# A hybrid decoder block on eight cores: a token split, stream and memory layout for each core

### What does this kernel compute?

```python
u = rms_norm(h, g_mix); z = u @ w_in                   # 1024 -> 512 lru | 512 gate | 512 pool
xc = causal_dwconv(z_lru, w_conv_lru, b_conv_lru)      # 4 taps
r, i = sigmoid(xc @ w_a + b_a), sigmoid(xc @ w_x + b_x)  # block-diagonal, 8 heads
a = exp(-8 * r * softplus(-lam))
lru = associative_scan(a, sqrt(1 - a * a) * i * xc)    # over all tokens before
y = concat([lru * gelu(z_gate), pool(z_pool)])         # windows of 2, 4, 8, 16 tokens
h = h + y @ w_out
up = causal_dwconv(rms_norm(h, g_ffn) @ w_up)          # 1024 -> 6144, 3 taps
h = h + (gelu(up_gate) * up_val) @ w_down              # 3072 -> 1024
h = h + sigmoid(rms_norm(h, g_ple) @ w_ple_gate + b) * (p @ w_ple_proj)
return rms_norm(h, g_final)
```

### What was edited?

Each of the eight cores gets its own shape (`Shape(cores, own, chunk, chunks, rows)`) and so its own program, chosen by a tree of three branches in place of one. `ORDER`, the order of the cores along the sequence, becomes 0, 4, 2, 6, 7, 3, 5, 1. Programs with two chunks are new: they load the own columns and two of the panels at other places and leave out what belongs to chunk 2. The big weight buffers are laid out for each program by its own sizes instead of by the largest; the raw ring of panels gets one shared place ahead of them.

| core | own before | stream before | own after | stream after |
|---|---|---|---|---|
| 0, 4 | 280 | 3 x 384 | 290 | 2 x 312 |
| 2 | 232 | 4 x 512 | 282 | 3 x 300 |
| 6 | 232 | 4 x 512 | 274 | 3 x 384 |
| 7 | 232 | 4 x 512 | 264 | 4 x 360 |
| 3 | 232 | 4 x 512 | 250 | 4 x 416 |
| 5 | 280 | 3 x 384 | 226 | 4 x 472 |
| 1 | 280 | 3 x 384 | 172 | 4 x 512 |

```diff
--- before.py
+++ after.py
@@ -50,8 +50,10 @@
     rows: int
 
 
-SHAPES = (Shape((0, 1, 4, 5), 280, 384, 3, 3),
-          Shape((2, 3, 6, 7), 232, 512, 4, 4))
+SHAPES = (Shape((0,), 290, 312, 2, 3), Shape((4,), 290, 312, 2, 3),
+          Shape((2,), 282, 300, 3, 3), Shape((6,), 274, 384, 3, 3),
+          Shape((7,), 264, 360, 4, 3), Shape((3,), 250, 416, 4, 4),
+          Shape((5,), 226, 472, 4, 4), Shape((1,), 172, 512, 4, 4))
 assert sum(len(s.cores) * s.own for s in SHAPES) == SEQ
 ORDER = [core for s in SHAPES for core in s.cores]
 OWNED = {core: s.own for s in SHAPES for core in s.cores}
@@ -193,19 +195,15 @@
             return ctx.enter_context(nc.semaphore(name))
 
 
-        most = OWN_MOST + HALO
         par = shared("par", [P, NPAR])
         tiny = shared("tiny", [P, 40 + 4 * CHUNKS_MOST * 4])
         eps_t = tiny[:, 16:17]
         at += 32
         whi_at, wlo_at = room(RING * PANEL * 4), room(RING * PANEL * 4)
         opening = shared("opening", [P, DT + DT * 2 * MOST], F32, whi_at - DT * 4)
+        raw_at = room(RAW_RING * PANEL * 4)
+        warm = shared("warm", [P, MOST], F32R, raw_at + (RAW_RING - 1) * PANEL * 4)
         x0, x1 = room(2 * DT * MOST * 4), room(2 * DT * MOST * 4)
-        w0 = room(max(2 * DT * LRU * 4, 2 * FT * OWN_MOST * 4 + aligned(GROUPS * most * 4) + aligned(PLE_TILES * OWN_MOST * 4)
-                      + P * 4 + DT * most * 4 - 2 * DT * MOST * 4))
-        w_end = at
-        warm = shared("warm", [P, MOST], F32R, w0 + 2 * DT * LRU * 4)
-        assert w0 + 2 * DT * LRU * 4 + MOST * 4 <= w_end
         ps = ctx.enter_context(nc.psum_tensor("ps", [P, 8, BANK], F32))
 
         par_in, gw_in, p_in, h_in = sem("par_in"), sem("gw_in"), sem("p_in"), sem("h_in")
@@ -274,8 +272,8 @@
             def place(name, shape_, dt=F32, offset=None):
                 return shared(f"{name}{number}", shape_, dt, offset)
 
-            bias_seg = place("bias_seg", [P, GROUPS * BEGUN])
-            rstd = [place(f"rstd{i}", [P, CHUNK]) for i in range(2)]
+            w0 = at
+            at += 2 * DT * LRU * 4
 
 
 
@@ -284,8 +282,10 @@
             xlo = [place(f"xlo{i}", [P, DT, CHUNK], F32R, o + DT * CHUNK * 4) for i, o in enumerate((x0, x1))]
             wl_hi = place("wl_hi", [P, DT, LRU], F32R, w0)
             wl_lo = place("wl_lo", [P, DT, LRU], F32R, w0 + DT * LRU * 4)
-
             tile = WIN * 4
+            after_f = max(x1 + 2 * FT * OWN * 4, w0 + 4 * PANEL * 4)
+            w_end = max(w0 + 2 * DT * LRU * 4, after_f + aligned(GROUPS * tile) + aligned(PLE_TILES * OWN * 4) + P * 4 + DT * tile)
+            at = w_end
             Yhi = place("Yhi", [P, DT, WIN], F32R, x0)
             zp_at = x0 + aligned(DT * tile)
             ZPS = place("ZPS", [P, GROUPS, WINP], F32, zp_at)
...
@@ -341,7 +343,7 @@
             assert 12 * CHUNK * 4 <= 6 * D * 4
             OUT = place("OUT", [P, DT, OWN], F32, x1)
 
-            raw = [place(f"raw{i}", [P, PANEL]) for i in range(RAW_RING)]
+            raw = [place(f"raw{i}", [P, PANEL], F32, raw_at + i * PANEL * 4) for i in range(RAW_RING)]
             R, I, S = ([[place(f"{n}{s}{p}", [P, 2, CHUNK], F32, (whi_at, r_at)[s] + (2 * i + p) * 2 * CHUNK * 4)
                          for p in range(PAIRS)] for s in range(2)] for i, n in enumerate(("R", "I", "S")))
             whi = [place(f"whi{i}", [P, PANEL], F32R, whi_at + i * PANEL * 4) for i in range(RING)]
...
@@ -471,6 +473,9 @@
 
                 def whole_panel(n):
                     sync.dma_start(whole[n][:], wpan[n]).then_inc(whole_in[n], 16)
+
+                def own_columns():
+                    sync.dma_start(xs[:].rearrange("p a b -> p (a b)"), x_own[:, 0:DT * WINP]).then_inc(xs_in, 16)
 
                 for i in range(PIECES):
                     x_piece(1, i)
@@ -485,11 +490,16 @@
                     for i in range(PIECES):
                         x_piece(t, i)
                     if t == 2:
-                        sync.dma_start(xs[:].rearrange("p a b -> p (a b)"), x_own[:, 0:DT * WINP]).then_inc(xs_in, 16)
+                        own_columns()
                         whole_panel(AT["pp", 0])
                         whole_panel(AT["pool",])
+                if CHUNKS == 2:
+                    own_columns()
 
                 sync.wait_ge(pe_step, STEP["L", LAST - 1, GROUPS - 1])
+                if CHUNKS == 2:
+                    whole_panel(AT["pp", 0])
+                    whole_panel(AT["pool",])
                 for n in range(AT["pp", 0]):
                     whole_panel(n)
                 for n in range(NATIVE, NATIVE + RAW_RING):
@@ -827,7 +837,8 @@
                 def last_conv_begun(p):
 
                     act.wait_ge(z_ready, PAIRS * LAST + p + 1)
-                    act.wait_ge(gated, PAIRS * (LAST - 2) + p + 1)
+                    if LAST >= 2:
+                        act.wait_ge(gated, PAIRS * (LAST - 2) + p + 1)
                     for j in range(2):
                         m = 2 * p + j
                         for s, (begin, end) in enumerate(CUT[LAST]):
@@ -843,7 +854,7 @@
                         act.wait_ge(state_kept, PAIRS * (t - 2) + p + 1)
                     elif slot_of(t):
 
-                        act.wait_ge(row_squared, (2 + p) * ROWS if t else CHUNKS * ROWS)
+                        act.wait_ge(row_squared, CHUNKS * ROWS)
                     for j in range(2):
                         a.activation(R[slot_of(t)][p][:, j, :], ps[:, bank_of(t, j), 0:CHUNK], ACT.Sigmoid, bias=col("b_a", 2 * p + j)
                                      ).then_inc(tanh_done, 1)
@@ -889,7 +900,7 @@
                 row_roots(1)
                 act.wait_ge(sp_done, 1)
                 for t in range(1, CHUNKS):
-                    if t == 1:
+                    if t == 1 and CHUNKS > 2:
                         row_squares(2, 0, 2)
                     rstd_out(t)
                     if t + 1 < CHUNKS:
...
@@ -1474,14 +1485,15 @@
 
         programs = [group(number, shape) for number, shape in enumerate(SHAPES)]
 
-        assert SHAPES[0].cores == (0, 1, 4, 5) and SHAPES[1].cores == (2, 3, 6, 7)
-
-        def by_core(eng, who, which, arg):
-
-            with eng.If(who % 4 < 2):
-                programs[0][which](arg)
+        def by_core(eng, who, which, arg, first=0, n=CORES):
+
+            if n == 1:
+                programs[next(k for k, s in enumerate(SHAPES) if first in s.cores)][which](arg)
+                return
+            with eng.If(who < first + n // 2):
+                by_core(eng, who, which, arg, first, n // 2)
             with eng.Else():
-                programs[1][which](arg)
+                by_core(eng, who, which, arg, first + n // 2, n // 2)
 
         block = ctx.enter_context(nc.Block())
 
```

### What did one profiled run look like?

How to read it: one execution, slowest core, us unless ns; L and a number is a source line. 1 busy time by engine, 2 the same in 40 slices (tenths; PEclk the granted TensorE clock), 3 DMA queues, 4 the chain that set the end, 5 groups by cost and what they waited for, 6 DMA issues and landing times.

```text
span 435.0 us, 7072 instructions; the slowest of 8 cores (422.2 to 435.0 us)
## 1 busy us (share of the span) xinstructions
PE 420.9 (97%) x2779; PEld 382.1 (88%) x2779; DVE 335.2 (77%) x534; ACT 281.8 (65%) x438; POOL 32.2 (7%) x48
## 2 busy tenths in 40 slices
PE   5999899999999999999999999999999999999993
PEld 4888666878667799999999999999999999999992
DVE  2583878999956999886999887988878767755544
ACT  2557799979449596567766665656666456554742
POOL 0000723223000000000000000000000000010000
PEclk8899999898899888999998998989889899999998
DMA  5999899009907740044477666555656688884002
GB/s 162 270 338 323 264 331 316 5 2 261 316 12 205 190 141 0 2 140 122 126 195 203 185 194 185 168 171 172 187 186 185 173 221 252 257 228 139 2 2 87
DMA packets 20775, 75.25 MB, mean 173 GB/s; under 512 B 2304, under 2 KB 3072, under 8 KB 20736
## 3 DMA queue, kind: packets, MB, share of 16 engines
q1 hardware_dynamic: 20736, 74.73, 57.0%
HBM read 73.77 MB, written 0.95 MB: 172 GB/s over the span
## 4 chain that ended last, share of the span: by engine, by line
PE 92%; DVE 3%; issue 2%; ACT 1%; DVEq 1%
PE ps L525 75%; PE ps L634 7%; PE ps L569 6%; PE ps L650 2%; DVE xlo L1259 1%; DVE X L1167 1%; PE ps L758 1%; DVEq L1526 1%; PE ps L576 0%; PE ps L666 0%; DVE OUT L1470 0%; PE ps L579 0%; PE ps L582 0%; PE ps L556 0%; ACT R L848 0%
## 5 line engine op out<-in xcount | busy, mean ns | idle before, releaser
L525 PE MATMUL ps<-Ulo,whi 128*128 128x234 f32 (+1 forms) x416 | 119.1, 286 | 0.0
L525 PE MATMUL ps<-Uhi,whi 128*128 128x234 f32 (+1 forms) x416 | 119.0, 286 | 0.0
L525 PE MATMUL ps<-Uhi,wlo 128*128 128x234 f32 (+1 forms) x416 | 118.5, 285 | 0.0
L1110 DVE TENSOR_TENSOR wlo<-raw,whi 128x1024 fp32r<-128x1024 f32 x76 | 90.8, 1222 | 21.7 <-ACT whi L777 21.7
L777 ACT ACTIVATE whi<-raw 128x1024 fp32r<-128x1024 f32 x76 | 78.8, 1051 | 23.0 <-PE ps L525 20.2
L525 PEld LDWEIGHTS ps<-Ulo,whi 128*128 128x128 f32 x416 | 84.7, 204 | 0.0
L525 PEld LDWEIGHTS ps<-Uhi,wlo 128*128 128x128 f32 x416 | 84.7, 204 | 0.0
L525 PEld LDWEIGHTS ps<-Uhi,whi 128*128 128x128 f32 x416 | 84.5, 203 | 0.0
L525 PE MATMUL ps<-Fhi,wlo 128*128 128x232 f32 x192 | 53.7, 280 | 0.0
L525 PE MATMUL ps<-Flo,whi 128*128 128x232 f32 x192 | 53.6, 279 | 0.0
L525 PE MATMUL ps<-Fhi,whi 128*128 128x232 f32 x192 | 53.6, 279 | 0.0
(11 more groups left out here) (160 smaller groups left out, 729.4 us busy)
## 6 DMA issues: line engine op xcount, KB each, us to landing
raw<-panels SPq DMA_DIRECT2D x80, 512.0 KB, 5.2
whole<-panels SPq DMA_DIRECT2D x19, 512.0 KB, 9.7
xraw<-x_chunks SPq DMA_DIRECT2D x12, 512.0 KB, 11.1
rows_r<-x_rows SPq DMA_DIRECT2D x8, 512.0 KB, 18.8
opening<-first SPq DMA_DIRECT2D x7, 512.0 KB, 8.5
rows<-x_rows SPq DMA_DIRECT2D x6, 512.0 KB, 16.4
raw<-x_rows SPq DMA_DIRECT2D x2, 512.0 KB, 18.1
xs<-x_own SPq DMA_DIRECT2D x1, 1000.0 KB, 13.5
```

The lines of the kernel that those rows point to most:

```text
L525: mm = pe.matmul(out, w, x, start=first and i == 0, stop=last and i == 2)
L1110: v.tensor_tensor(low(n)[:], raw[slot(n)][:], f32(high(n)[:]), ALU.subtract).then_inc(panel_lo, 1)
```

### What were the times without the change?

| | us |
|---|---|
| time, median of 3 runs | 422.16 |
| profiled execution, its slowest core (core 2) | 435.0 |
| spans of cores 0, 1, 4, 5 (280 own, stream 1152) | 425.6, 422.2, 429.8, 430.7 |
| spans of cores 2, 3, 6, 7 (232 own, stream 2048) | 435.0, 434.9, 429.7, 429.8 |
| busy on core 2: TensorE, VectorE, ScalarE, GpSimd | 420.9, 335.2, 281.8, 32.2 |

### What happened to the run time?

The edit cost 2.8% of the run time.

The changed kernel takes 435.74 us, the median of 4 executions (433.25 to 436.05), against 422.64 us of the kernel before: a ratio of 1.028, with a 95% interval of 1.0226 to 1.0335. (The two medians alone divide to 1.031; a ratio with an interval is taken here from the single executions, and not from the medians.) It is slower, where 417.5 us were forecast.

The account below looks back on a forecast made before the run. TensorE was taken to bound the kernel, the slowest core setting the time: stream savings and added own tokens put cores 3 and 7 near 429 us against 435.0, about 1.2% less, hence 417.5 us, range 409 to 424 us.

Parts of the forecast that it names:

- The step that failed: On every core: TensorE's matmuls follow almost without a gap, so time is matmul count times width; the slowest core counts.
- Core 7, -34 us of stream and +26 to +32 us of own tokens, together -2 to -8: Core 7's stream and own-token stages against its own 429.8 us: the saving outweighs the added work, landing near 429 us.
- the own term: Core 7's added own tokens, 2112 split matmuls plus unsplit projections: 0.8 to 1.0 us a token, +26 to +32 us.
- Core 3, with 18 own tokens more and 384 stream tokens less, -4 to -8 us: Core 3: +14 to +18 us own and -21.6 us stream against 435 us of its old kind, landing near 429 us.
- Cores 0 and 4, with two chunks, about -20 us: Two-chunk cores: losing 528 stream tokens for 10 own ones saves about 20 us; they don't set the end.
- Core 1, with 172 own tokens, some -45 us: Core 1's own-token stage: it loses 60 own tokens, some 45 us, and does not set the end.
- The strongest way to the other side: Cores 0 and 4 find panels not landed or split, core 7's own term is the full 1.0 us: about 427 us.
- Core 7 beside cores 4 and 5: Core 7 estimated instead from cores 4 and 5, which have the same span at 280 tokens: +2 to +5 us.
- The level: Slowest core: near 429 us against 435.0 us on the earlier profile page, about 1.2% less; 417.5 us was predicted.

### Why was the prediction wrong?

**The main cause.** Every engine of a core reaches its program through a tree of three branches, where one branch stood before. Behind a taken branch ScalarE and SyncE of core 7, which takes all three, stood for 3.2 to 6.5 us, and TensorE of that core stood for 16.0 us before its first product, which came at 22.8 us (9.5 before); the second chunk of data was issued at 36.3 us (12.4 before). With the tree alone put on the kernel before, the time rose to 436.34 us, a ratio of 1.0289, against 1.028 for the whole change; with the tree of the changed kernel turned round, so that core 7 takes none, the ratio was 0.9993.

**The step that failed** is the one that took a core's time as its number of matmuls times their width. It priced the work in the programs and gave the way to them nothing, and so the forecast put core 7 at 429 us beside 435 us of before. Measured is a step from 418.3 to 434.0 us, and the tree alone, on the old split, takes core 7 to 434.9 us, +16.6.

The Trainium skill tells of such stalls in "Runtime: NRT & Kernel Launch", section "Instruction fetch mechanics": instructions are fetched ahead strictly in sequence, and a taken branch whose target is outside the two pages held must wait for a fetch of the target page by DMA. The traces agree as far as they reach: 3.2 to 6.5 us behind each branch that core 7 takes, and up to 7.9 us where data traffic was heavy. What fills these gaps they don't show. In "Advanced Engine Details and Errata", section "Control Flow Timing", it puts a compare-and-branch at about 108 ns; the record of ScalarE and SyncE here is 45 to 50 ns long, and the gap behind it 70 to 130 times that.

How the cores fared, with the number of branches each takes to its program (spans in us; "deep tree" is the tree of three branches, and "old split" the token split of the kernel before):

| core | branches before / deep tree | before | old split, deep tree | changed kernel | changed, tree turned round, second profile (branches) |
|---|---|---|---|---|---|
| 0 | 0 / 0 | 413.3 | 411.2 | 397.0 | 415.5 (3) |
| 1 | 0 / 1 | 415.3 | 422.5 | 418.9 | 418.9 (2) |
| 2 | 1 / 1 | 418.2 | 421.7 | 407.4 | 418.6 (2) |
| 3 | 1 / 2 | 418.5 | 430.4 | 424.2 | 414.9 (1) |
| 4 | 0 / 1 | 414.9 | 417.9 | 402.3 | 417.0 (2) |
| 5 | 0 / 2 | 414.9 | 425.6 | 419.5 | 414.1 (1) |
| 6 | 1 / 2 | 418.4 | 424.1 | 416.5 | 412.1 (1) |
| 7 | 1 / 3 | 418.3 | 434.9 | 434.0 | 419.3 (0) |

The column "old split, deep tree" beside "changed kernel" holds the tree fixed and shows what the split and the layout do. The number of branches doesn't tell all. Core 2 takes one with either tree and lost 3.5 us by the deep one, where its branch passes two programs in place of one; that the distance matters fits this, but was not varied by itself.

**Core 7, -34 us of stream and +26 to +32 us of own tokens, together -2 to -8.** Both terms held. The comparison is with the old split under the same tree, between two marks in the chain of waits: the first mean-square matmuls, in the second up panel, and those of the final norm. In the old split they start at 216.96 and 424.86 us, in the changed kernel at

```profile
193.98 0.45 PE ps L729 x2
...
423.10 3.58 PE ps L768 x16
```

Between the marks it is 229.1 in place of 207.9 us, +21.2. The own matmuls that lie ahead of the first mark (projections, output projection, the first up panels) took 6.0 us more, so the own term is +27.2 us, 0.85 us a token. The rest of the stretch ahead of the mark, the way in and the stream, is 26.1 us shorter: 32.2 us less of matmul time, which is what 608 tokens make at the measured 0.41 and 0.84 ns a column, against 6.1 us more in which TensorE stood idle (26.9 in place of 20.8), 4.7 of them in the one gap inside the program. A wait of 2.9 us that the old split had behind the stream is gone. The span fell by 0.9 us, from 434.9 to 434.0: the idle time, and not the price of a column, is why it fell no further.

**Core 3, with 18 own tokens more and 384 stream tokens less, -4 to -8 us.** Right under the same tree: 430.4 to 424.2 us, -6.2. Against the kernel before it ended 5.7 us later, as it takes a second branch.

**Cores 0 and 4, with two chunks, about -20 us.** They gained 14.2 and 15.6 us under the same tree, and as forecast they don't set the end.

**Core 1, with 172 own tokens, some -45 us.** This missed. The figure was against a core with 232 tokens behind the same stream; under the same tree and with the same one branch such a core (core 2 of the old split) took 421.7 us and core 1 took 418.9, 2.8 us less. Against core 1 of the kernel before it is 3.6 us slower. The forecast priced a column at 0.32 ns, from 282 against 234 columns, and carried that down to 174. The step of a split matmul has a floor: 60 us held 540 of 174 columns, 539 of 228 and 538 of 234, all at the full granted clock, so 111 ns each, and 518 of 252 columns, 115.8 ns. Below about 234 own tokens a core gains next to nothing in its 2112 split matmuls by giving more away. Core 1 gave away 108 tokens for 896 more of stream and won nothing by it.

The Trainium skill puts a weight load at the number of its columns over 1.2, in ns ("TensorE: Matmul & The Clock Gate", section "LDWEIGHTS (loading the stationary operand)"), which for 128 columns is an estimate of 107 ns. The measured floor of 111 ns lies near it; that the weight load is what makes it was not tested by a run.

**The strongest way to the other side** was given as late panels on the two-chunk cores and core 7's own term at its full size, 427 us. Neither set the time: those cores were the earliest to end, at 397.0 and 402.3 us, and core 7's own term was 0.85 us a token.

**Sums.** Three don't come out as the forecast wrote them. Core 7 beside cores 4 and 5 has 288 stream tokens more and 16 own tokens less: at 56 ns and 0.8 to 1.0 us that is 0 to +3 us, not +2 to +5. Core 1's 60 own tokens are 48 to 60 us at that price, not some 45. And 429 against 435.0 us is 1.4% less, not 1.2%. None of them bears on the outcome.

**The level.** The forecast carried a ratio over from a page at a granted clock near 0.93. On that page the floor of 111 ns reads as 121.2 ns and looks like a price per column. At the same level as the timed runs the heavy kinds of before end at 418 us, with the light ones 3 to 5 us ahead of them, so there was less to balance than 435.0 against 422.2 us suggested.

### What carries over to other kernels?

A program for each core is paid at the door: count the taken branches between the start and each core's program, price each at 3 to 6 us on ScalarE, VectorE, TensorE and SyncE, less where it passes one short program, and put the core that ends last where the tree falls through. If a wait in the opening depends on engines that are still on their way through such branches, the memory idles with them. And before moving work between cores, find the width below which a matmul's step stops falling: giving away columns under it buys no time, here under about 234 columns.

### What did the runs show of the hardware?

- A taken branch on the slowest core was followed by 3.2 to 6.5 us without an instruction; with the memory at 272 GB/s between 10 and 20 us the gaps on ScalarE were 4.5, 7.9 and 6.7 us. One branch was nearly free: on core 1, SyncE's second chunk followed 0.7 us after the parameters, across a single program of SyncE. On core 2, whose one branch passes two programs, it followed after 5.3 us. GpSimd went through its three branches on core 7 between 5.2 and 8.1 us.
- The way out costs as well. From the last output store issued to the end of the span core 7 took 2.4 us where its program stood last, and 5.9 us where it stood first (the changed kernel and the same with its tree turned round). The difference fits a jump over the other programs; no run separates it.
- TensorE's 13 opening matmuls ended at 6.9 us; core 7 then had none until 22.8 us, and the granted clock of its stretches from 10 to 30 us is 0.50, which is 1.2 GHz, so the late start was also a slow one: on that core the stream's first matmuls of 360 columns came 0.30 us apart, and 0.16 us once the clock was full.
- A split matmul took 111.1 ns with 174 columns and 111.5 ns with 234.
